# A third group of row places in two more value stretches, and key rows dealt into VectorE's waits

## What was changed

Two more stretches get a third group of places: the values of layer 1, tile 0 from their round 2 on (four places in `hc` and `hT`), and the values of layer 1, tile 1 from their round 2 on. For that the scores of the sample tile and a set of scratch tiles move to other homes, and the first load of the sample mixer's states waits until the sum of tile 0 is taken. GpSimd waits for `lent_space` before the first fetch into each lent group; VectorE signals it at the end of the mixers of tile 1 and of the sample tile. And key rows get fixed places in VectorE's order: 14 after each half's attention products in the mixer of tile 1 (with a rate of 0 until then), 13 in each half of the sample mixer, 5 and 2 around `weigh`, and 10 before the scores of the last sample tile. `spread_of` is the variance code of the mixer's end, which the sample tile now runs before its last weights.

```diff
+LENDERS = 3
 LATE_AT = round_at(1, 1, 1, 0)
+FIRST_LENT = (2, 2)
 LAST_AT = round_at(1, SAMPLE, 1, SHORT // GRP)
-LENDINGS = ((round_at(1, 0, 1, 0), round_at(1, 1, 0, 0)),)
+LENDINGS = ((round_at(0, 0, 1, FIRST_LENT[0]), round_at(0, 1, 0, 0), LENT),
+            (round_at(0, 1, 1, FIRST_LENT[1]), round_at(0, SAMPLE, 0, 0), LENT + 1),
+            (round_at(1, 0, 1, 0), round_at(1, 1, 0, 0), LENT + 2))
...
+        slots += [hc[:, 0, :], hc[:, SAMPLE, :], HT(0), HT(SAMPLE)]
+        slots += [hc[:, 1, :], HT(1), C(10), C(12)]
         slots += [C(1), C(2), hc[:, 0, :], hc[:, SAMPLE, :]]
...
-            return other_desk if li and t == 1 else usual_desk
-
-        sample_scores = C(12)[:, 512:1024].rearrange("p (n k) -> p n k", n=4)
+            return other_desk if (li, t) in ((1, 1), (0, SAMPLE)) else usual_desk
+
+        sample_scores = [home[:, 512:1024].rearrange("p (n k) -> p n k", n=4) for home in (C(3), C(12))]
...
+                            if not hh and not q:
+                                sp.wait_ge(total_taken, 1)
...
-                if any(n == lo + NGRP for lo, hi in LENDINGS):
+                if g >= LENT and not use:
                     pool.wait_ge(lent_space, w.next(lent_space))
...
+            def rows_now(n):
+                for _ in range(min(n, stream.left)):
+                    stream.left -= 1
+                    row_product()
...
+            def weights_between(li, t, rate):
+
+                rest_rows()
+                open_rows(li, t, 64, 64, rate)
+                rows_now(5)
+                weigh(li, t, 0)
+                rows_now(2)
+                build(li, t, 0)
...
                 if t == 1:
-                    weights_due(0, 0, 0)
-                    open_rows(0, 0, 64, 64, RATES["core1"])
+                    weights_between(0, 0, 0.0)
...
                             attention(b)
                             level_part(b, 1)
                             dve.sem_inc(operand_written, 1)
+                            if t:
+                                rows_now(14)
+                        stream.rate = RATES["core1"]
...
                     tt(b["tt"], b["tt"], fill(), ADD, vector_drained)
+                    rows_now(13)
...
-                    weights_due(0, 1, hh)
                     if hh == 0:
-                        open_rows(0, 1, 64, 64, RATES["core2"])
+                        weights_between(0, 1, RATES["core2"])
+                    else:
+                        rest_rows()
+                        spread_of(y)
+                        weigh(0, 1, 1)
+                        build(0, 1, 1)
...
                 dve.sem_inc(operand_written, 1)
                 dve.sem_inc(region_free, 1)
+                if t:
+                    dve.sem_inc(lent_space, 1)
...
-                    weights_due(1, 0, 0)
-                    open_rows(1, 0, 64, 64, RATES["gla"])
+                    weights_between(1, 0, RATES["gla"])
...
-                if li and t == SAMPLE:
-                    open_rows(1, 1, 64, 64, RATES["out"])
...
+                if li and t == SAMPLE:
+                    rows_now(10)
...
-            weights_due(1, 1, 0)
+            weights_between(1, 1, RATES["out"])
```

More of the change, by code:

```diff
@@ L87, in groups_at @@
         return (0, 1, 2, 3)
-    return (0, 1, LENT) if any(lo <= n < hi for lo, hi in LENDINGS) else (0, 1)
+    for lo, hi, group in LENDINGS:
+        if lo <= n < hi:
+            return (0, 1, group)
+    return (0, 1)
 def places():
-    turn, uses, table = 0, [0] * (LATE_GRP + 1), []
+    turn, uses, table = 0, [0] * (LATE_GRP + LENDERS), []
     for n in range(LAST_AT):
@@ L292, in program @@
         gates_raised = sem("gates_raised")
-        rows_landed = [sem(f"rows_landed{i}") for i in range(GRP * (LATE_GRP + 1))]
-        rows_used = [sem(f"rows_used{i}") for i in range(GRP * (LATE_GRP + 1))]
+        rows_landed = [sem(f"rows_landed{i}") for i in range(GRP * (LATE_GRP + LENDERS))]
+        rows_used = [sem(f"rows_used{i}") for i in range(GRP * (LATE_GRP + LENDERS))]
         acts_ready = sem("acts_ready")
@@ L1348, in mix, with spread_of @@
                     dve.sem_inc(operand_written, 1)
+            def spread_of(y):
+                mean, var = s16[:, 0, :], s16[:, 1, :]
+                done(dve.tensor_reduce(mean, heads(y, RH, RK), AXX, ADD))
+                ts(mean, mean, 1.0 / RK, None, MUL)
+                tt(heads(y, RH, RK), heads(y, RH, RK), bc(mean, RK), SUB)
+                tt(zz, y, y, MUL)
+                done(dve.tensor_reduce(var, heads(zz, RH, RK), AXX, ADD))
+                ts(var, var, 1.0 / RK, LNX_EPS, MUL, ADD)
             def core(t):
@@ L1514, in core @@
                     scalar_done()
[L1516 to L1522, removed]
+                if not sample:
+                    spread_of(y)
+                var = s16[:, 1, :]
                 dve.sem_inc(vector_result, 1)
@@ L1740, in out @@
                             rr = slice(32 * blk, 32 * blk + 32)
-                            done(dve.tensor_copy(sample_scores[rr, :, :], ps[rr, 0:512].rearrange("p (n k) -> p n k", n=4)))
+                            done(dve.tensor_copy(sample_scores[li][rr, :, :], ps[rr, 0:512].rearrange("p (n k) -> p n k", n=4)))
                         else:
@@ L1766, in out @@
                     for m in range(4):
-                        top16(d.top_s[:, 0, m, :], d.top_i[:, 0, m, :], sample_scores[:, m, :], d.rest[:, 0:P])
+                        top16(d.top_s[:, 0, m, :], d.top_i[:, 0, m, :], sample_scores[li][:, m, :], d.rest[:, 0:P])
                     choose(li, SAMPLE, 0, PH // COPIES)
```

## The program it belongs to

```python
s1, i1 = lax.top_k(s[:, :, 0], PEER_TOPK)
s2, i2 = lax.top_k(s[:, :, 1], PEER_TOPK)
...
expert = (jnp.take_along_axis(i1, pos // PEER_TOPK, axis=-1) * PEER_NKEYS
          + jnp.take_along_axis(i2, pos % PEER_TOPK, axis=-1))
gate = jax.nn.softmax(sc, axis=-1)
ue = jnp.take(u, expert, axis=0)
act = jax.nn.gelu(jnp.einsum('thed,td->the', ue, xt).astype(f32), approximate=False)
ve = jnp.take(v, expert, axis=0)
return jnp.einsum('the,thed->td', (gate * act).astype(xt.dtype), ve)
```

## Baseline

| what | value |
|---|---|
| time, median of 3 (range) | 2893.99 us (2891.7 to 2909.56) |
| profiled execution, its time and its span | 2900.08 us, 2898.0 us |
| busy: PE / DVE / POOL / ACT | 66% / 55% / 45% / 10% |
| DMA | 840.72 MB, mean 290 GB/s, of it 604.05 MB in the queue of the row fetches |
| chain that ended last, by engine | PE 32%, DVE 26%, DMA 19%, POOL 12%, issue 7%, ACT 3% |

### Profiler output for the unedited kernel

How to read it: one execution, slowest core, us unless ns; L and a number is a source line. 1 busy time by engine, 2 the same in 40 slices (tenths; PEclk the granted TensorE clock), 3 DMA queues, 4 the chain that set the end, 5 groups by cost and what they waited for, 6 DMA issues and landing times.

```text
span 2898.0 us, 26674 instructions
## 1 busy us (share of the span) xinstructions
PE 1915.9 (66%) x10129; PEld 1222.0 (42%) x10129; DVE 1594.9 (55%) x2987; ACT 280.5 (10%) x442; POOL 1302.7 (45%) x1160
## 2 busy tenths in 40 slices
PE   6889848748868767566777666787258854553543
PEld 2378613348826346354243246463135433350100
DVE  5354386775834556768202256867942748765033
ACT  1111010101100010100000201011101010000000
POOL 0000013532634554656343343455754765467774
PEclk8889989877889887687888887888579976776767
DMA  7610676963879896778989878699888998789998
GB/s 269 236 68 1 240 308 260 368 218 106 270 285 331 309 327 215 248 247 279 344 339 346 298 254 291 239 347 403 304 307 342 409 368 290 296 332 368 409 410 320
DMA packets 198169, 840.72 MB, mean 290 GB/s; under 512 B 25486, under 2 KB 26430, under 8 KB 185244
## 3 DMA queue, kind: packets, MB, share of 16 engines
q0 software_dynamic: 165888, 604.05, 57.0%
q1 hardware_dynamic: 28756, 230.60, 20.8%
q10 hardware_dynamic: 3400, 4.38, 0.5%
HBM read 828.63 MB, written 10.31 MB: 289 GB/s over the span
## 4 chain that ended last, share of the span: by engine, by line
PE 32%; DVE 26%; DMA 19%; POOL 12%; issue 7%; ACT 3%; PEld 1%; SPq 0%; ACTq 0%; DVEq 0%; POOLq 0%; PEldq 0%
PE psum L1934 30%; DVE arena L1121 10%; POOL arena L716 9%; DMA arena<-in_peer_v,idx_v 7%; DVE arena L1101 7%; DMA arena<-in_peer_u,idx_u 3%; POOL wring L716 3%; DMA wring<-in_ada_w 2%; DVE hT L1101 1%; DMA wring<-in_peer_v,idx_u 1%; DVE hc L1101 1%; DMA out<-arena 1%; ACT arena L762 1%; PE psum L1952 1%; DVE arena L1107 1%
## 5 line engine op out<-in xcount | busy, mean ns | idle before, releaser
L716 POOL DMA_INDIRECT arena<-in_peer_u,idx_u x560 | 717.2, 1281 | 1041.1 <-DVE acts L1121 495.7
L1934 PE MATMUL psum<-arena 128*32 128x512 f32 (+6 forms) x3662 | 622.0, 568 | 454.2 <-DMA arena<-in_peer_v,idx_v 187.6
L1121 DVE CUSTOM_DVE_ANT_0 arena<-arena,hc 128x1024 f32<-128x1024 f32 x544 | 644.9, 1225 | 105.2 <-DMA arena<-in_peer_u,idx_u 79.7
L716 POOL DMA_INDIRECT arena<-in_peer_v,idx_v x428 | 425.1, 993 | 457.3 <-PE psum L1934 337.4
L1934 PEld LDWEIGHTS psum<-arena 128*32 128x32 f32 (+2 forms) x3662 | 325.9, 171 | 673.1 <-issue 484.2
L1934 PE MATMUL psum<-pick,ident 128*128 128x256 f32 x1038 | 264.5, 410 | 45.1 <-DVEq L1380 36.7
L1934 PEld LDWEIGHTS psum<-pick,ident 128*128 128x128 f32 x1038 | 207.1, 205 | 132.3 <-issue 54.6
L1934 PE MATMUL psum<-wring,arena 128*32 128x512 f32 (+3 forms) x728 | 208.9, 653 | 62.1 <-DMA wring<-in_peer_v,idx_v 36.8
L1934 PE MATMUL psum<-hT,wring 128*128 128x128 f32 (+3 forms) x1824 | 233.9, 290 | 11.2 <-ACT arena L762 7.5
L1934 PEld LDWEIGHTS psum<-hT,wring 128*128 128x128 f32 (+1 forms) x1824 | 222.0, 195 | 33.3 <-issue 15.0
L1934 PE MATMUL psum<-wring,hT 128*128 128x512 f32 (+1 forms) x480 | 186.7, 546 | 4.8 <-PE psum L1934 1.8
(11 more groups left out here) (234 smaller groups left out, 1796.7 us busy)
## 6 DMA issues: line engine op xcount, KB each, us to landing
wring<-in_ada_w SPq DMA_DIRECT2D x24, 2048.0 KB
wring<-in_peer_wq SPq DMA_DIRECT2D x24, 2048.0 KB
wring<-in_rw_w_rkv SPq DMA_DIRECT2D x12, 2048.0 KB
wring<-in_gla_w_in SPq DMA_DIRECT2D x12, 2048.0 KB
wring<-in_rw_wo SPq DMA_DIRECT2D x6, 2048.0 KB
wring<-in_gla_wo SPq DMA_DIRECT2D x6, 2048.0 KB
vring<-mod_d SPq DMA_DIRECT2D x20, 512.0 KB
arena<-in_peer_u,idx_u POOLq DMA_INDIRECT x560, 6.2
```

The costliest lines, as they stand in the source:

```text
L716: pool.indirect_dma_start(slot(s, n), None, v_rows if side else u_rows, bass.IndirectOffsetOnAxis(index, 0)).then_inc(rows_landed[s], 16)
L1121: dve.tensor_tensor_reduce(slot(s, n), slot(s, n), hidden(li, t), 1.0, 0.0, MUL, ADD, acts[:, (3 * li + t) % 2, col:col + 1]).then_inc(row ...
L1934: return nc.tensor.matmul(out, lhsT, rhs, start=start, stop=stop)
```

## Forecast, written ahead of the run

The prediction took VectorE's chain of waits in the first mixers and two groups of places limiting value fetches as bounds; 30, 20, 15 and 20 us sum to 85 us, from 2894 to about 2810 us, range 2755 to 2868 us.

## Timing with the edit

New time over old: 0.973, so faster.

| | before | after |
|---|---|---|
| median (range) | 2899.41 us (2891.7 to 2909.56) | 2819.34 us (2815.89 to 2826.6) |
| ratio, 95% interval | | 0.973 (0.9699 to 0.9762) |
| profiled execution, its time and its span | 2900.08 us, 2898.0 us | 2818.87 us, 2817.0 us |
| busy: PE / DVE / POOL | 66% / 55% / 45% | 67% / 57% / 46% |
| DMA | 840.72 MB, 290 GB/s | 840.72 MB, 298 GB/s |

The change makes the kernel 80 us faster; in the two profiled executions it is 81 us. As much data moves as before. VectorE, ScalarE and GpSimd are busy for the same time within 3 us; TensorE is busy 26 us less (1915.9 us before, 1889.8 us after), at a mean granted clock of 0.813 instead of 0.807. The rest of what went is waiting.

What follows compares the result with a forecast made beforehand.

Steps and rivals of the forecast that it cites:

- rows 50 us: Layer 1's first mixers: key rows moved out of VectorE's fills into idle times, counted at 30 us (tile 1) and 20 (sample).
- groups 35 us: Value stretches of layer 1: a third group of places speeds fetches, counted at 15 us (tile 0) and 20 us (tile 1).
- Rows in the mixer of tile 1: Some 28 rows go into two waits, 7 between weight steps; 40 us, counted as 30 since the ring holds 8 rows.
- 35 x 1.15 = 40 us off the fills: Mixer of tile 1: 35 key rows, about 1.15 us apart, leave VectorE's back-to-back fills, saving 40 us before the cut to 30.
- Rows in the sample mixer: Sample mixer: 26 rows move, 30 us, counted as 20 because its first loads now wait for the first tile's sum.
- its slower outcome: Lent-place fetch holds GpSimd until mixer's end, 14 rows overrun their waits: about 2925 us; chance 0.04 of over 1% slower.
- Third group in the values of tile 0: Stretch falls from 185 to 160 us by the rate ratio 327/379; of 25 us, 15 counted.
- the way to a slower kernel: First fetch into a lent place holds all of GpSimd's later fetches until the mixer ends; part of the 2925 us case.
- the 2925 us of that sentence: Whole kernel's time if both gains, from moved rows and lent places, turn into new stalls.
- Third group in the values of tile 1: Stretch falls from 305 to 265 us by the rate ratio 329/379; of 40 us, 20 counted, part being TensorE/VectorE-bound.

## Afterwards

### Why the prediction was right, and where it was not

The main cause of the outcome is the third group of places in the value stretches of layer 1. Alone it took the kernel from 2906.75 to 2847.34 us (ratio 0.979), while the dealing of key rows alone gave 2879.23 us (0.9912). With two groups DMA moved 327 and 329 GB/s in those stretches, because GpSimd waited for TensorE to give a place back; with three it moved 388 and 384 GB/s, and TensorE's waits for value rows fell from 36.5 to 9.4 us and from 59.9 to 23.0 us. The forecast of 2810 us, 85 us less, met 2819 us, 80 us less in the medians. Its direction was right, and both gains came in the stretches where it looked for them. That the sum came out within 5 us is luck: rows 50 us, groups 35 us were forecast, the runs show 26 and 61 us, and the two errors, of some 25 us each, cancel.

- **Rows in the mixer of tile 1, counted at 30 us: 18 to 22 us in the traces.** The idle times were there and were filled: the first run of 14 rows took 651.4 to 670.8 us, and the wait of 20.66 us behind it was 0.84 us. This was the gain, but 40 us of rows did not turn into 40 us. VectorE's fills of the attention products, once freed of rows, now wait 0.56 to 0.96 us each for TensorE, and 9 rows that had stood at the end of the mixer before had cost nothing there: 52.1 us with them, 52.3 us without, as the idle time took their place. The step that failed is "35 x 1.15 = 40 us off the fills": rows were priced as if all of them stood on the path.
- **Rows in the sample mixer, counted at 20 us: 12 to 18 us.** Each half of this mixer takes 3 to 4 us more up to the end of the wait in which its 13 rows stand, and 9 us less after it. In the first half the rows fitted, and 3.19 us of the wait of 18.47 us were left; but TensorE's product came later, since TensorE waited 9.9 us for its state loads where it had waited 5.6 us. In the second half 17 rows, the 13 and 4 that the rate deals, took 27.6 us, 7.3 us of them waits for fetches, and filled more than the wait of 17.65 us that had stood there. The rest, 6 us, is the mixer's end, where no rows are left over and the variance code stands earlier; no run took these two apart. The forecast had taken 10 us off because the first state load now waits for the first tile's sum. That reason is not borne out: with the rows alone, where this load waits for nothing, TensorE waited 11.7 us for state loads in the first half and the mixer gained 12.5 us, no more than with it. Rows that overrun a wait for want of fetches, which the forecast named for its slower outcome, are what the second half shows.
- **Third group in the values of tile 0, counted at 15 us of 25: right in size, 14 us in the trace and 15 to 20 us by undoing it alone.** The stretch itself gained 24 us, as the ratio of 327 GB/s to the 379 GB/s of a stretch with a third group said. Ten were lost again in front of it (17.7 us at the output product, of which 7.7 us came back before the stretch), where GpSimd's first fetch into a lent place waited 23.6 us for the mixer's end and TensorE 27.1 us for its rows. The forecast named this hold as the way to a slower kernel. It happened, and the sum had it only as a remark that the lent places come free late; but it cost 10 us, where 115 us lie between the forecast and the 2925 us of that sentence. With the first lending begun two rounds later the kernel took 2807.64 us and the wait was 5.0 us.
- **Third group in the values of tile 1, counted at 20 us of 40: 34 to 38 us in the traces of the change, 44 us with the groups alone.** This is the largest term and the one most underrated. It was cut in half because part of the stretch was taken to be bound by TensorE and VectorE. The trace before speaks against that cut: in 300 us of that stretch TensorE, which frees the places, waited 59.9 us for value rows itself, and VectorE's long waits there were for TensorE. With the third group TensorE's waits fell by 37 us. The ratio of the rates alone, 305 us x 329/379, a gain of 40 us, would have been nearly right.
- **Layer 2, left out of the sum:** between -5 and +6.5 us in the seven traces, nothing that can be told from scatter.

### What to carry to other kernels

A fetch queue that waits for places is priced by comparing its rate with that of a stretch of the same kernel that has one place more; where the engine that frees the places waits for rows itself, as TensorE did here for 59.9 us of 300 us, the ratio of the rates came nearer (40 us, measured 34 to 44 us) than the same figure cut in half. Before a buffer is lent to a queue that works in order, look at who frees it and what is queued behind the first use: starting the loan two rounds later was a change of one number and gave 12 us. Work moved out of a busy chain into a wait is worth only what the chain, without it, doesn't spend waiting for the next engine: here the forecast counted 61 rows of 1.15 us, 70 us, moved within the two mixers, and all the dealt rows together gave 26 us.

### What the runs showed of the hardware that was not expected

A fetch of 128 key rows mostly takes GpSimd about twice as long while VectorE's row products run back to back; a few fetches in such runs stay at 0.94 us. In the trace of the change, at the first 14 rows dealt into a wait, GpSimd's timeline reads:

```profile
657.20 1.98 POOL L727 DMA_INDIRECT arena<-in_peer_u,idx_u  x1 [0.30 <-issue]
659.49 1.99 POOL L727 DMA_INDIRECT arena<-in_peer_u,idx_u  x1 [0.31 <-issue]
661.78 1.99 POOL L727 DMA_INDIRECT arena<-in_peer_u,idx_u  x1 [0.30 <-issue]
664.08 0.94 POOL L727 DMA_INDIRECT arena<-in_peer_u,idx_u  x1 [0.30 <-issue]
665.32 0.94 POOL L727 DMA_INDIRECT arena<-in_peer_u,idx_u  x1 [0.30 <-issue]
```

The products stand at 1.15 us from each other up to 662.9 us and are spaced from 665.4 us on, as VectorE's timeline shows (here and below without the 0.08 us reads of each sum between the products):

```profile
661.74 1.22 DVE L1132 CUSTOM_DVE_ANT_0 arena<-arena,hc 128x1024 f32<-128x1024 f32 x1
662.92 1.23 DVE L1132 CUSTOM_DVE_ANT_0 arena<-arena,hc 128x1024 f32<-128x1024 f32 x1
665.42 1.23 DVE L1132 CUSTOM_DVE_ANT_0 arena<-arena,hc 128x1024 f32<-128x1024 f32 x1 [1.27 <-DMA arena<-in_peer_u,idx_u]
```

So a ring of 8 places is refilled at 2.29 us a row while it is emptied at 1.15 us a row, and a run of rows longer than the ring ends in waits for DMA. The products of the last tile of layer 2 give a contrast in the same trace. They take one factor out of PSUM instead of SBUF and follow each other at 1.28 us:

```profile
2722.13 1.22 DVE L1132 CUSTOM_DVE_ANT_0 arena<-arena,psum 128x1024 f32<-128x1024 f32 x1
2723.40 1.22 DVE L1132 CUSTOM_DVE_ANT_0 arena<-arena,psum 128x1024 f32<-128x1024 f32 x1
2724.69 1.22 DVE L1132 CUSTOM_DVE_ANT_0 arena<-arena,psum 128x1024 f32<-128x1024 f32 x1
```

GpSimd's fetches beside them stay at 0.94 us:

```profile
2722.13 0.94 POOL L727 DMA_INDIRECT wring<-in_peer_u,idx_u  x1 [0.31 <-issue]
2723.37 0.94 POOL L727 DMA_INDIRECT wring<-in_peer_u,idx_u  x1 [0.30 <-issue]
2724.61 0.94 POOL L727 DMA_INDIRECT arena<-in_peer_u,idx_u  x1 [0.30 <-issue]
```

So a busy VectorE by itself does not lengthen a fetch. Whether the second factor in SBUF or the closer spacing of the products does it was not tested.

With a third group, fetches go out back to back for long parts of the stretch, one each 1.24 us; in the change 16 fetches take 20 us in the second half of the values of tile 0, as they do in the values of layer 2, tile 1, with four groups. A lent group more would find little to gain there. Which of the two sets that pace, GpSimd's issue or the DMA engines (DMA share 1.00 in that window), was not tested. The rates stand against one figure of the Trainium skill: "DMA: Bandwidth & Descriptors", section "Where 436 GB/s comes from", names about 358 GB/s as what binds a core's transfers between HBM and SBUF, and 435 GB/s as the ceiling of the fabric. Here one core alone took 388 GB/s for 152 us, above the first figure and below the second, so for a core that runs alone the measurement decides against the first as a bound.
